# Reordering VectorE's and TensorE's work within a head of a gated delta-rule stage

**Profile.** How to read it: one execution, slowest core, us unless ns; L and a number is a source line. 1 busy time by engine, 2 the same in 40 slices (tenths; PEclk the granted TensorE clock), 3 DMA queues, 4 the chain that set the end, 5 groups by cost and what they waited for, 6 DMA issues and landing times.

```text
span 2801.5 us, 53058 instructions
## 1 busy us (share of the span) xinstructions
PE 2728.7 (97%) x22084; PEld 2390.5 (85%) x22084; DVE 1435.1 (51%) x2761; ACT 1184.4 (42%) x2115; POOL 1471.0 (53%) x809
## 2 busy tenths in 40 slices
PE   7999999999999999999999999999999999999999
PEld 5888888778888888889888897899997898898999
DVE  3777326656664666405666125443184766712560
ACT  3222235334553322223222246544455565555553
POOL 2444444443324444444444442498884576596887
PEclk9999999999999999999999999999999999999999
DMA  7555323320001555434555327266563343354465
GB/s 270 193 205 196 120 85 92 96 72 4 4 4 53 188 173 173 143 98 145 179 176 170 105 93 139 85 199 187 174 191 115 114 151 121 103 177 143 150 191 165
DMA packets 105974, 380.98 MB, mean 136 GB/s; under 512 B 11367, under 2 KB 16648, under 8 KB 104456
## 3 DMA queue, kind: packets, MB, share of 16 engines
q1 hardware_dynamic: 87304, 310.47, 35.6%
q10 hardware_dynamic: 18432, 67.12, 6.8%
HBM read 373.34 MB, written 4.19 MB: 135 GB/s over the span
## 4 chain that ended last, share of the span: by engine, by line
PE 90%; POOL 3%; ACT 3%; DVE 2%; issue 1%; DMA 1%; SPq 0%; ACTq 0%; DVEq 0%
PE bank L233 25%; PE bank L235 24%; PE bank L234 24%; POOL weights_lo L226 2%; PE bank L1075 2%; DMA ada_first<-w_ada 1%; PE upper_banks L233 1%; PE upper_banks L235 1%; PE upper_banks L234 1%; PE upper_banks L1882 1%; PE upper_banks L1865 1%; PE bank L1856 1%; PE upper_banks L1052 1%; PE upper_banks L1202 1%; PE bank L1189 1%
## 5 line engine op out<-in xcount | busy, mean ns | idle before, releaser
L226 POOL TENSOR_TENSOR weights_lo<-weights_landing,weights_hi 128x1024 fp32r<-128x1024 f32 x554 | 1337.1, 2418 | 1149.0 <-ACT weights_hi L216 1147.6
L216 ACT ACTIVATE weights_hi<-weights_landing 128x1024 fp32r<-128x1024 f32 x554 | 587.2, 1061 | 1158.3 <-PE bank L235 1040.4
L233 PE MATMUL bank<-normed_hi,weights_lo 128*128 128x256 f32 (+1 forms) x2776 | 924.8, 333 | 3.0 <-DVE normed_lo L736 1.7
L234 PE MATMUL bank<-normed_lo,weights_hi 128*128 128x256 f32 (+1 forms) x2776 | 917.7, 331 | 0.0
L235 PE MATMUL bank<-normed_hi,weights_hi 128*128 128x256 f32 (+1 forms) x2776 | 917.5, 331 | 0.0
L233 PEld LDWEIGHTS bank<-normed_hi,weights_lo 128*128 128x128 f32 x2776 | 522.4, 188 | 69.3 <-issue 4.4
L235 PEld LDWEIGHTS bank<-normed_hi,weights_hi 128*128 128x128 f32 x2776 | 522.3, 188 | 56.3
L234 PEld LDWEIGHTS bank<-normed_lo,weights_hi 128*128 128x128 f32 x2776 | 522.5, 188 | 55.8
L233 PE MATMUL bank<-hidden_hi,weights_lo 128*128 128x256 f32 (+1 forms) x1026 | 340.4, 332 | 0.0
L234 PE MATMUL bank<-hidden_lo,weights_hi 128*128 128x256 f32 (+1 forms) x1026 | 339.9, 331 | 0.0
L235 PE MATMUL bank<-hidden_hi,weights_hi 128*128 128x256 f32 (+1 forms) x1026 | 339.8, 331 | 0.0
(11 more groups left out here) (473 smaller groups left out, 3685.4 us busy)
## 6 DMA issues: line engine op xcount, KB each, us to landing
weights_landing<-w_up SPq DMA_DIRECT2D x176, 512.0 KB, 3.5
ada_rows<-w_ada_rows ACTq DMA_DIRECT2D x128, 512.0 KB, 4.4
weights_landing<-w_down SPq DMA_DIRECT2D x88, 512.0 KB, 3.5
weights_landing<-w_dn SPq DMA_DIRECT2D x33, 512.0 KB, 3.5
weights_landing<-w_mlp_up SPq DMA_DIRECT2D x32, 512.0 KB, 4.1
weights_landing<-w_mlp_down SPq DMA_DIRECT2D x32, 512.0 KB, 3.7
weights_landing<-w_gate SPq DMA_DIRECT2D x24, 512.0 KB, 4.1
weights_landing<-w_xbc SPq DMA_DIRECT2D x24, 512.0 KB, 3.5
```

What stands on the lines that cost most here:

```text
L216: k.nc.scalar.activation(k.WH[:, u % SLOTS, :], k.W[:, u % LANDS, :], ACT.Copy).then_inc(*k.AC.mark(("unit hi", u)))
L226: k.nc.gpsimd.tensor_tensor(k.WL[:, u % SLOTS, :], k.W[:, u % LANDS, :], k.WH[:, u % SLOTS, :].bitcast(F32), ALU.subtract).then_inc(*k.PO. ...
L233: nc.tensor.matmul(out, ll, rh, start=start, stop=False, skip_group_check=True)
L234: nc.tensor.matmul(out, lh, rl, start=False, stop=False, skip_group_check=True)
```

**Starting point.**

| | us |
|---|---|
| median of 3 runs | 2804.19 |
| lowest, highest run | 2803.45, 2814.49 |
| the profiled execution's own time | 2803.45 |
| its span | 2801.5 |
| TensorE busy | 2728.7 (97%) |
| GpSimd busy | 1471.0 (53%) |
| VectorE busy | 1435.1 (51%) |
| ScalarE busy | 1184.4 (42%) |

**Computes.**

```python
def _gated_delta_chunked(q, k, v, g, beta):
    ...
    gc = jnp.cumsum(_to_chunks(g, DN_CHUNK), axis=-1)
    decay = jnp.exp(jnp.where(causal, gc[..., :, None] - gc[..., None, :], -jnp.inf))
    kb = k * beta[..., None]
    lower = jnp.where(strict, jnp.einsum('nhcid,nhcjd->nhcij', kb, k) * decay, 0.0)
    rhs = jnp.concatenate([v * beta[..., None], kb * jnp.exp(gc)[..., None]], axis=-1)
    uw = lax.linalg.triangular_solve(lower, rhs, left_side=True, lower=True, unit_diagonal=True)
    u, w = uw[..., :dv], uw[..., dv:]
    qk = jnp.einsum('nhcid,nhcjd->nhcij', q, k) * decay
    ...
    def step(state, inp):
        u_c, w_c, qk_c, qg_c, kd_c, a_c = inp
        v_new = u_c - jnp.einsum('nhik,nhkv->nhiv', w_c, state)
        o = jnp.einsum('nhik,nhkv->nhiv', qg_c, state) + jnp.einsum('nhij,nhjv->nhiv', qk_c, v_new)
        state = state * a_c[..., None, None] + jnp.einsum('nhjk,nhjv->nhkv', kd_c, v_new)
        return state, o
```

**Modification.** Four groups of work change their place in the order of an engine; no instruction is added or removed. On TensorE the turns of the next head's keys and values at s = 6 go ahead of the products dy. On VectorE both directions of `lower` go ahead of the update of the state at s = 4 (before, direction 1 came behind it); `differences` come behind the update of the state; `products` move from s = 3 to the end of s = 4; and `turned(i + 1, 0)` moves behind the gated product, to the end of the head.

```diff
--- before.py
+++ after.py
@@ -1237,10 +1237,10 @@
             if t is not None:
                 for d in range(2):
                     head_vn_pe(k, pe, i - 1, t, d)
+            if after and s == LAST:
+                head_kv_pe(k, pe, i + 1)
             for d in range(2 if levels else 0):
                 head_dy_pe(k, pe, i, s, d)
-            if after and s == LAST:
-                head_kv_pe(k, pe, i + 1)
             if s == 1 and i >= 2:
                 head_stat_pe(k, pe, i - 2)
             if t is not None:
@@ -1512,10 +1512,8 @@
                 sums(i, s, d)
             for d in range(2 if levels and s < SMALL else 0):
                 turned(i, s, d)
-            if levels and s == SMALL - 1:
-                lower(i, 0)
-            if after and s in (2, 3):
-                differences(i + 1, s - 2)
+            for d in range(2 if levels and s == SMALL - 1 else 0):
+                lower(i, d)
             if t is not None and t < CHUNKS - 1:
                 for d in range(2):
                     c = ORDER[d][t]
@@ -1527,9 +1525,9 @@
                     else:
                         ins = nc.vector.tensor_copy(k.S[d][:], ck(B[5], d))
                     ins.then_inc(*k.DV.mark(("head", i - 1, "state", t, d)))
-            if levels and s == SMALL - 1:
-                lower(i, 1)
-            if after and s == 3:
+            if after and s in (2, 3):
+                differences(i + 1, s - 2)
+            if after and s == 4:
                 for d in range(2):
                     products(i + 1, d)
             if after and s == 5:
@@ -1537,12 +1535,12 @@
             if i >= 2 and s == 2:
                 dve.wait_ge(*k.PE.after("head", i - 2, "stat"))
                 nc.vector.tensor_copy(k.ostat[:, 4 * i - 8:4 * i - 4], B[5][:, 256:512].rearrange("p (c t) -> p c t", t=64)[:, :, 0]).then_inc(*k.DV.mark(("head", i - 2, "ostat")))
-            for d in range(2 if after and s == LAST else 0):
-                turned(i + 1, 0, d)
             if i and s == LAST:
                 dve.wait_ge(*k.AC.after("head", i - 1, "sq_o"))
                 z = k.z[:, i - 1, :]
                 nc.vector.scalar_tensor_tensor(z, B[4][:], C["dn_o_gain"], z, ALU.mult, ALU.mult).then_inc(*k.DV.mark(("head", i - 1, "gated")))
+        for d in range(2 if after else 0):
+            turned(i + 1, 0, d)
     dve.wait_ge(*k.PE.after("head", DN_HEADS - 1, "stat"))
     nc.vector.tensor_copy(k.ostat[:, 4 * DN_HEADS - 4:4 * DN_HEADS], B[5][:, 256:512].rearrange("p (c t) -> p c t", t=64)[:, :, 0]).then_inc(*k.DV.mark(("head", DN_HEADS - 1, "ostat")))
```

**Outcome.** The kernel now needs 1.0% more time.

The kernel takes 2834.51 us after the change (2830.76 to 2838.72) against 2805.76 us before: the ratio is 1.0103, interval 1.0090 to 1.0116, so it is 28.7 us slower.

What follows compares the result with a forecast made beforehand. TensorE was taken to set the pace of the head stage, busy 24.8 of 27 us. Per head 1.4 + 0.5 - 0.3 = 1.6 us, times 7 heads 11 us, gave 2815 us, range 2802 to 2826.

Steps and rivals of the forecast that it cites:

- a price of zero: VectorE, state update ahead of the decay differences: takes nothing off TensorE, which is not waiting there; no term in the sum.
- The products and the state update: VectorE, step 4 into step 5: vnew 1.8 us late behind second lower and products, 1.4 us of it reaching TensorE.
- The credit: VectorE, end of step 3: products leave the place where they end as the next vnew begins, worth at most 0.3 us.
- The turns: TensorE, turns of keys and values ahead of dy: they wait for the query products, about 0.5 us of idle.
- the way to the other side: Head stage: issue waits absorbed in new waits and ScalarE's copies and scalings 1 us sooner per head: 2797 us; faster 0.06.
- the late turned blocks hide: End of the head: the late gated product and turned blocks hide behind u; no term in the sum.
- GpSimd's later masks: GpSimd in the head stage: the masks' later start should still fit, its idle being large; no term in the sum.
- The clock: TensorE's granted clock, 1.00 before: more idle could lower it, making the kernel slower; no size given.

**Why the prediction was wrong.**

It was forecast that a head would become 1.6 us longer, 11 us or 0.4% in all, with a range from 2802 to 2826 us. The direction held; the size did not. At the full clock a head became 3.62 us longer (27.55 to 31.17 us), and the kernel 28.7 us slower (2805.8 to 2834.5 us).

**The main cause: two pieces of VectorE's work were put where TensorE has to wait for them.** In each head VectorE makes the differences (subtractions that prepare the next head's decay factors), the products (the next head's triangular system), an update of the recurrent state, and vnew (the new values of a chunk). The differences were put behind the state update, which itself waits for TensorE; the products were put ahead of a vnew that TensorE waits for. With both put back in their old places, a head takes 28.18 us: these two moves are 2.99 of the 3.62 us. Putting the second group of the lower transposes (blocks turned for the last step of the head) ahead of the state update adds 0.42 us, and the turns of keys and values with the turned blocks add 0.21 us, which is within the scatter of the heads. These are steps between measured kernels, taken in this order, so they sum to the whole.

**The step that failed: what moving the differences costs.** The prediction asked only what the state update gains by going first, found that TensorE was not waiting for it, and gave that move a price of zero. It did not ask what waits for the work that goes last. Two things do: an exponential on ScalarE reads the differences, and TensorE's products of keys and queries overwrite the PSUM bank (an output buffer of TensorE) that the differences read. The state update must wait for TensorE (VectorE idle for 0.80 us in the trace after), so the differences, which were ready, start only when TensorE has already come to those products; TensorE then stands for 0.94 us. Moved alone in the kernel before, the differences made a head 1.59 us longer, of which 0.93 us is this wait and 0.47 us one behind the late exponential, and the kernel 0.27% slower (2817.7 us). Put back alone in the kernel after, they gave 1.37 us per head. This missing term is about as large as the whole forecast sum.

The Trainium skill, page "PSUM — Partial Sum Buffer", section "Engine vs sequencer instructions", states that VectorE's and ScalarE's queues are strict first in, first out. The trace agrees: with the differences behind the state update, VectorE sat idle for 0.80 us, and the differences ran only after the state update.

**The products and the state update.** The prediction had vnew starting 1.8 us late behind the products and a late state update, of which 1.4 us would reach TensorE, less a credit of 0.3 us for freeing the products' old place. Products put back alone gave 1.34 us, and the lower transposes ahead of the state update cost 0.42 us: about 1.8 us where 1.1 was forecast. The mechanism was right, the size was not. One part that escaped it is that TensorE waits directly at the product that reads the state (0.39 us), not only later at the output product (0.52 us). The credit did not show: the vnew behind the products' old place waited 2.41 us for TensorE instead, which came late from the products of keys and queries.

**The turns.** TensorE's wait to turn the next keys and values was forecast at 0.5 us and is 0.58 us in the trace, with another 0.22 us at the product u that follows. But with only the turns and the turned blocks (VectorE's transposes for the next head's first product) moved, a head is 0.21 us longer, so the forecast 0.5 us stood at most in small part in the time. The earlier turns let ScalarE's copies of them start 2.0 us into the head instead of 2.6, the products that hang on ScalarE took 2.05 us instead of 2.33, and the time in which TensorE waits for nothing that the profile shows fell from 7.7 to 5.5 us in six heads. The prediction had named such gains, but only as the way to the other side. With the turns put back and the turned blocks left behind the gated product, the kernel was no faster (2834.6 us), because the next head's first product then waited 0.45 us for its turned blocks. That the late turned blocks hide, as forecast, holds only with the turns moved too. GpSimd's later masks fit, as forecast: none of TensorE's waits names GpSimd.

**The clock** was named as a risk and not priced. In one head after the change the granted clock, by stretches of 2 us (bounds, length, busy us, instructions, clock, DMA share, GB/s):

```profile
766.00:768.00 2.00, 1.81 (x54) 1.00 0.02 4
768.00:770.00 2.00, 1.48 (x8) 0.61 0.00 0
770.00:772.00 2.00, 2.00 (x16) 0.50 0.03 8
...
776.00:778.00 2.00, 1.98 (x10) 0.50 0.00 0
778.00:780.00 2.00, 2.00 (x74) 0.83 0.00 0
780.00:782.00 2.00, 2.00 (x26) 1.00 0.04 8
```

From about 768 us to 778 us TensorE ran at 1.2 instead of 2.4 GHz, after 15 us in which it had waited several times; three other heads of that execution with the same waits stayed at 1.00, so what decides is not shown. The head with most of this stretch took 34.59 us, 3.4 us more than its neighbours at the full clock (31.17 us on average). It was the only such stretch in the five steady heads of that execution, and none fell there in the execution before; behind these heads, to the end of the stage, the mean clock was 0.93 after and 1.00 before. So the sum is: six heads at 3.62 us make 21.7 us, and the first one 2.1 us (24.61 against 22.52 us); the rest of the 28.7 us, about 5 us, is of the size of one or two such stretches. The two profiled executions lie further apart than the medians, 2838.9 against 2801.5 us: 32.0 us of that is in the head stage and 5.4 us behind it, where nothing was changed. Over all executions on record the mean granted clock is 0.9864 after (29 executions) and 0.9875 before (14, taken beside the first experiments). From these an estimate is 6 us more at half clock per execution, about 2 us at the price of the stretch above. By this estimate the clock is a part of the rest; it was not tested by a run, and the other part stays open.

The Trainium skill, page "TensorE: Matmul & The Clock Gate", section "What's actually happening", states that the clock is gated by how busy TensorE has been, and lists two states, 1.2 and 2.4 GHz; the trace agrees, with 0.50 and 1.00 in whole stretches and other values only where a stretch holds the change.

**What to carry to other kernels.**

When work changes places on an in-order engine, price both sides. What goes first gains only if someone waits for it. What goes last inherits every wait of what is now ahead of it, here 1.4 to 1.6 us per head for two pieces of 1.1 us that had been ready. For each moved piece, list on every engine who waits for it: those that read its result, and those that overwrite what it reads. In a repeated stage the mean length of one period at the full clock resolves a few tenths of a microsecond, where the time of a whole run scatters by several.

**What the runs showed of the hardware that was not expected.**

A stretch of 10 us at half clock, worth 3.4 us, began at the end of a head in which none of the added waits on TensorE was longer than 1 us. No such stretch fell in the same heads of the kernel before, nor with the differences alone moved (all five steady heads at 1.00). Heads of the kernel after with the same waits kept the full clock, so the runs do not show that the waits are the cause.
